# Finer work units, four exponential buffers and a 128-row sample bias in a streaming encoder layer

## The diff under test

- The unit `at` becomes two, `sc` (scores and exponentials) and `sm` (sums), each with its own place in the order. The exponentials have four buffers instead of two; the two new ones are the buffers of the middle part's normalised rows.
- The gating units and the follow-up of each head leave the middle stream for streams of their own, "gate" and "head"; so does the load of a tile's x, "load". The transposed head output moves from rows 8 to 11 of the work buffer to rows 0 to 3.
- The bias of the sample scores, a product over 2 rows, gets 128 rows, of which 126 are zero.
- The durations by which units are ordered are changed.
- In `weigh` four multiplications on VectorE become two of twice the width.

```diff
-Q0, GT0, AT0, U0 = 0, 4, 8, 8
+Q0, GT0, AT0, U0 = 0, 4, 0, 8
-MIX = (8, 9, 10, 11, 4, 5, 6, 7)
+MIX = (0, 1, 2, 3, 4, 5, 6, 7)
-    return 2 if t in FAST else 1
+    return BEHIND[t in FAST][t % NQ > 0]
+BEHIND = ((1, 1), (2, 2))
-        units += [("xf", after)] + dn(1, after)
+        units += ([("xf", after)] if after < 2 else []) + dn(1, after)
...
     for i, (h, J) in enumerate(steps):
-        units.append(("at", t, i))
-        for _ in range(2 if t == ORDER[0] else 1):
-            if gate:
-                units.append(gate.pop(0))
-        if h > 0:
-            units += [(late, t, h - 1) for late in FOLLOW[(t % NQ > 0) + 2 * (t in FAST)].get(J, ())]
-    units += [("at", t, len(steps) + j) for j in range(behind(t))]
-    units += [("af", t, 3), ("as", t, 3), ("ag", t, 3), ("afT", t, 3)]
+        units.append(("sc", t, i))
+        if i >= behind(t):
+            units.append(("sm", t, i - behind(t)))
+    units += [("sm", t, len(steps) - behind(t) + j) for j in range(behind(t))]
...
+def gate_units(t):
+    units = [("ga", t)] + [u for b in range(4) for u in (("gb", t, b), ("mix", t, b))]
+    if t == ORDER[0]:
+        units += [("qbd", SMP), ("ga", SMP), ("sn", 0), ("gb", SMP, 0), ("sp", 0), ("mix", SMP, 0)]
+        units += [(k, b) for b in range(1, NSMP) for k in ("sn", "sp")]
+    return units
+
+def head_units(t):
+    return [(k, t, h) for h in range(4) for k in ("af", "as", "ag", "afT")]
...
-MM5, MM2, MM1, TR = 0.217, 0.109, 0.085, 0.065
-ACT5, DVE5, POW = 0.62, 0.70, 1.3
+BACKLOG = 0.7
+MM5, MM2, MM1, TR = 0.216, 0.109, 0.057, 0.056
+ACT5, DVE5, POW = 0.60, 0.69, 1.13
...
     if k == "xf" and u[1] > 1:
-        return Work([("lnb", 3, u[1] - 2, b) for b in range(4)])
+        return Work([("y", u[1] - 2)])
...
     if k == "af":
-        return Work([("O", t, u[2])], 0.0, [("DVE", 3.6, ("ao", t, u[2]))])
+        return Work([("O", t, u[2])], 0.0, [("DVE", 3.2, ("ao", t, u[2]))])
...
     if k == "ss":
         n = u[1]
-        return Work([("kv", n), ("qbS",), pace(n)] + ..., 0.72, [("ACT", ACT5, ("sE", n))], [("D", None, ("sE", n))])
+        return Work([("kv", n), ("qbS",), pace(n)] + ..., 0.45, [("ACT", ACT5, ("sE", n))], [("D", None, ("sE", n))])
     if k == "sv":
         n = u[1]
-        return Work([("sE", n)] + ..., 0.8, [("PE", 0.0, ("sPV", n)), ("DVE", 1.1, ("sac", n))], [("D", None, ("sac", n))])
+        return Work([("sE", n)] + ..., 0.45, [("PE", 0.0, ("sPV", n)), ("DVE", 1.1, ("sac", n))], [("D", None, ("sac", n))])
...
         if work.ops and not work.pe:
-            t = max(t, self.free.get(work.ops[0][0], 0.0))
+            t = max(t, self.free.get(work.ops[0][0], 0.0) - BACKLOG)
...
+        elif u[0] == "lnb" and u[1] == 3 and u[2] < LAST and u[3] == 3:
+            self.done[("y", u[2])] = self.at(u) + 8.0
...
     streams = {
+        "load": [("load", t, ("xf", t)) for t in ORDER[2:]],
         "norm": [("norm", p, u) for p in places for u in norm_units(p)],
         "smp": [("smp", 0, u) for u in sample_units()],
         "mid": [("mid", p, u) for p in places if tile(p) is not None for u in mid_units(tile(p))],
+        "gate": [("gate", t, u) for t in ORDER for u in gate_units(t)],
+        "head": [("head", t, u) for t in ORDER for u in head_units(t)],
...
-        for rank, name in enumerate(("norm", "mid", "smp", "mem", "dense")):
+        for rank, name in enumerate(("load", "norm", "head", "mid", "gate", "smp", "mem", "dense")):
...
-        biasL = sb("biasL", [2, 160], BF16)
-        biasR = sb("biasR", [2, 512], BF16)
+        biasL = sb("biasL", [128, 160], BF16)
+        biasR = sb("biasR", [128, 512], BF16)
...
-        Pt = [[Pj[j][:, m, :] for j in range(2)] for m in range(2)]
+        Pj += [xn[1][j][:, :].rearrange("p (m t) -> p m t", t=TT) for j in range(2)]
+        Pt = [[Pj[j][:, m, :] for j in range(4)] for m in range(2)]
...
-            def attention(t, i):
-                if t in FAST:
-                    sums(t, i - 2)
-                    scores(t, i)
-                else:
-                    scores(t, i)
-                    sums(t, i - 1)
...
-                        op = e.matmul(o_bank[k][:, c:c + 129], lhsT=Pt[m][J % 2][:, qb * 128:(qb + 1) * 128], rhs=vS[:, J, h, :],
+                        op = e.matmul(o_bank[k][:, c:c + 129], lhsT=Pt[m][J % 4][:, qb * 128:(qb + 1) * 128], rhs=vS[:, J, h, :],
...
-                P = Pj[J % 2]
+                P = Pj[J % 4]
...
-                for b in range(4):
-                    op = e.tensor_scalar(out=av[:, b, :], in0=o(1, b), scalar1=rz[:, 4 + b:5 + b], scalar2=None, op0=ALU.mult)
+                for k, c in ((6, 129), (7, 0)):
+                    b = 2 * (k - 6)
+                    op = e.tensor_tensor(out=av[:, b:b + 2, :], in0=PS[k][:, c:c + 258].rearrange("p (b n) -> p b n", n=129)[:, :, 0:128],
+                                         in1=rz[:, 4 + b:6 + b].unsqueeze(2).to_broadcast([128, 2, 128]), op=ALU.mult)
...
-            e.dma_start(out=biasL[:, :], in_=bl_d).then_inc(*M.landed("biasl"))
-            e.dma_start(out=biasR[:, :], in_=br_d).then_inc(*M.landed("biasl", ("biasl",)))
+            e.memset(biasL[:, :], 0.0)
+            e.memset(biasR[:, :], 0.0).then_inc(*M.inc("sample_p", ("bias0",)))
+            pool.wait_ge("bias0")
+            e.dma_start(out=biasL[0:2, :], in_=bl_d).then_inc(*M.landed("biasl"))
+            e.dma_start(out=biasR[0:2, :], in_=br_d).then_inc(*M.landed("biasl", ("biasl",)))
```

More of the change, by code:

```diff
@@ L220, in mid_units @@
     units += [(k, v, j) for k in ("wg_", "wu_") for j in range(2) for v in with_sample(t)]
[L221 to L224, removed]
     steps = attn_steps(t)
     for i, (h, J) in enumerate(steps):
-        units.append(("at", t, i))
-        for _ in range(2 if t == ORDER[0] else 1):
-            if gate:
-                units.append(gate.pop(0))
-        if h > 0:
-            units += [(late, t, h - 1) for late in FOLLOW[(t % NQ > 0) + 2 * (t in FAST)].get(J, ())]
-    units += [("at", t, len(steps) + j) for j in range(behind(t))]
-    units += [("af", t, 3), ("as", t, 3), ("ag", t, 3), ("afT", t, 3)]
-    assert not gate
+        units.append(("sc", t, i))
+        if i >= behind(t):
+            units.append(("sm", t, i - behind(t)))
+    units += [("sm", t, len(steps) - behind(t) + j) for j in range(behind(t))]
     units += [("out", "wout", t, j) for j in range(4)]
@@ L307, in work_of @@
         s = t == SMP
-        pe = 2 * (TR + 0.01 if s else MM5)
+        pe = 2 * (TR if s else MM5)
         shared = f == 1 and t == ORDER[0]
@@ L327, in work_of @@
             deps += [("mul", f, SMP, fc - 2)] if fc > 1 else []
-            return Work(deps, KC * (TR + 0.01), [("ACT", 0.28, None), ("DVE", 0.3, ("sgm", f, SMP, fc))], [("D", None, ("sgm", f, SMP, fc))], chunk, fc % 2)
-        return Work(deps + [("sgm", f, SMP, fc)], KC * (TR + 0.01), [("DVE", 0.3, ("mul", f, SMP, fc))], [("D", None, ("mul", f, SMP, fc))], chunk, fc % 2)
+            return Work(deps, KC * TR, [("ACT", 0.28, None), ("DVE", 0.3, ("sgm", f, SMP, fc))], [("D", None, ("sgm", f, SMP, fc))], chunk, fc % 2)
+        return Work(deps + [("sgm", f, SMP, fc)], KC * TR, [("DVE", 0.3, ("mul", f, SMP, fc))], [("D", None, ("mul", f, SMP, fc))], chunk, fc % 2)
     if k == "ds":
@@ L385, in work_of @@
     nb = blocks(t)
-    mm5 = TR + 0.01 if s else MM5
+    mm5 = TR if s else MM5
     x1 = ("xn", 0, t, nb - 1)
@@ L420, in work_of @@
         b = u[2]
[L421 to L446, removed]
@@ new lines, in work_of @@
+        return Work([("gb", t, b)] + [("uT", t, g) for g in range(4)], 8 * TR, [("DVE", DVE5, u)], [("F", None, u) if t in FAST else ("M", 4, u)])
+    if k == "sc":
+        Q, i = t % NQ, u[2]
+        h, J = attn_steps(t)[i]
+        n = 4 - max(J - 4 * Q, 0)
+        pieces = (2 if n > 2 else 1) if h == 0 else 1
+        extra = 1 if J >= 4 * Q else 0
+        ops = [("ACT", 0.25 * (pieces + extra) + 0.215 * n, ("E", t, i))]
+        if extra:
+            ops.append(("DVE", 0.4, ("P", t, i)))
+        return Work([("qT", t, h), ("kT", t, h // 2)], 0.2 + 0.0535 * n, ops, [("P", None, ("E", t, i))] if t in FAST else [("M", 3, ("E", t, i)), ("M", 4, ("E", t, i))])
@@ L447, in work_of @@
+    if k == "sm":
+        Q, i = t % NQ, u[2]
+        h, J = attn_steps(t)[i]
+        deps = [("vS", t, h // 2), ("E", t, i)] + ([("P", t, i)] if J >= 4 * Q else [])
+        return Work(deps, 2 * (4 - max(J - 4 * Q, 0)) * MM1, [("PE", 0.0, ("O", t, h))] if J == 4 * Q + 3 else [],
+                    [("M", 5 + b, ("ao", t, h)) for b in range(3)] if J == 0 else [])
     if k == "af":
-        return Work([("O", t, u[2])], 0.0, [("DVE", 3.6, ("ao", t, u[2]))])
+        return Work([("O", t, u[2])], 0.0, [("DVE", 3.2, ("ao", t, u[2]))])
@@ L484, in work_of @@
         b = u[1]
-        return Work([("kT", t, 0), ("kT", t, 1), ("qbd", t)] + ([("snm", b - 1)] if b else []), 0.45, [("ACT", 0.4, ("snE", b)), ("DVE", 0.6, ("snm", b))],
```

(69 more changed lines are left out.)

2 lines of the change are left out of this document (removed).

## What the kernel has to compute

```python
def trunk_layer(x, k_past, v_past, mem_k, mem_v, layer_idx, p):
    x = post_norm(x, swiglu_half(x, p['ffn1_w_gu'], p['ffn1_w_down']), p['ln1_g'], p['ln1_b'])
    z = x @ p['w_in']                       # q | k | v | gu | gv, 512 columns each
    q, k, v, gu, gv = jnp.split(z, [...], axis=-1)
    # 4 heads, two softmax maps per head, ALiBi, mask by chunks of 64, weights p0 - lam * p1
    a = diff_attention(q, k_all, v_all, q_start, lam)
    a32 = a32 * lax.rsqrt(jnp.mean(jnp.square(a32), axis=-1, keepdims=True) + LN_EPS)
    # v normalised, multiplied by a lower-triangular 128 x 128 matrix per group, times u
    g_out, v_rows = spatial_gating(jax.nn.gelu(gu), jax.nn.gelu(gv), ...)
    x = post_norm(x, jnp.concatenate([a, g_out], axis=-1) @ p['w_out'], p['ln2_g'], p['ln2_b'])
    x = post_norm(x, cross_attention(x, mem_k, mem_v, p['cross_wq'], p['cross_wo']), p['ln3_g'], p['ln3_b'])
    x = post_norm(x, swiglu_half(x, p['ffn2_w_gu'], p['ffn2_w_down']), p['ln4_g'], p['ln4_b'])
    return x, k, v, v_rows
```

## The kernel as it stood

| | |
|---|---|
| median of 3 runs | 3395.28 us (3392.49 to 3420.88) |
| span of the profiled execution, slowest core | 3389.6 us (cores: 3372.1 to 3389.6) |
| PE busy | 3130.3 us (92%), mean granted clock 0.966 |
| DVE busy | 1684.4 us (50%) |
| ACT busy | 1054.0 us (31%) |
| POOL busy | 254.7 us (8%) |
| chain that ended last | PE 79%, DMA 12%, DVE 3%, issue 2%, ACT 2% |

### One profiled run, no edit

One profiled execution on the slowest core, in us unless ns is written; L12 is line 12 of the kernel. 1 busy time (PEld: TensorE's weight loads), 2 busy tenths in 40 slices (PEclk: granted clock), 3 DMA queues, 4 the chain that ended last, 5 costly groups with the idle time before them and its releaser, 6 DMA issues.

```text
span 3389.6 us, 62938 instructions; the slowest of 8 cores (3372.1 to 3389.6 us)
## 1 busy us (share of the span) xinstructions
PE 3130.3 (92%) x23380; PEld 1969.6 (58%) x23380; DVE 1684.4 (50%) x3477; ACT 1054.0 (31%) x1584; POOL 254.7 (8%) x409
## 2 busy tenths in 40 slices
PE   7998878999999998999899999999999988989796
PEld 3655744565646575565756656565665556547455
DVE  3244543565434644445546564457544546344634
ACT  1023143412143224542242331432224322552110
POOL 1011101110000000000011111101000000000000
PEclk9999988999999999999999999999999999999899
DMA  8997977987876555446387988769554453414578
GB/s 166 193 188 172 206 149 150 193 205 213 222 192 178 174 175 149 126 124 201 131 208 189 236 191 217 194 160 219 187 160 151 131 182 125 125 56 149 181 223 269
DMA packets 183504, 598.04 MB, mean 176 GB/s; under 512 B 21794, under 2 KB 35236, under 8 KB 177704
## 3 DMA queue, kind: packets, MB, share of 16 engines
q1 hardware_dynamic: 136872, 457.94, 41.3%
q0 software_dynamic: 46336, 136.08, 25.3%
HBM read 642.57 MB, written 87.43 MB: 215 GB/s over the span
## 4 chain that ended last, share of the span: by engine, by line
PE 79%; DMA 12%; DVE 3%; issue 2%; ACT 2%; SPq 0%; POOL 0%; DVEq 0%; ACTq 0%; POOLq 0%
PE psa L1027 20%; PE psd L1027 11%; PE psa L1074 10%; PE pso L1141 5%; PE psd L1074 5%; PE pso L1129 5%; PE pso L1297 4%; PE pss L1129 3%; PE pss L1141 3%; PE pss L1276 2%; DMA sb_ring<-w_gu 2%; PE pso L1027 2%; DMA scr_dn<-sb_ring 2%; DMA sb_ring<-scr_dn 1%; DMA scr_win<-sb_ring 1%
## 5 line engine op out<-in xcount | busy, mean ns | idle before, releaser
L1027 PE MATMUL psa<-sb_xb,sb_ring 128*128 128x512 bf16 x3512 | 842.3, 382 | 25.2 <-DMA sb_xb<-xpT 17.2
L1074 PE MATMUL psa<-sb_ring,sb_hT 128*128 128x256 bf16 x3608 | 560.6, 274 | 4.9 <-DVE sb_r L1632 1.8
L1027 PEld LDWEIGHTS psa<-sb_xb,sb_ring 128*128 128x128 bf16 x3512 | 332.5, 98 | 385.7 <-issue 39.1
L1027 PE MATMUL psd<-sb_xb,sb_ring 128*128 128x512 bf16 x1848 | 463.3, 384 | 13.9 <-DVE sb_sg L1679 4.3
L1074 PEld LDWEIGHTS psa<-sb_ring,sb_hT 128*128 128x128 bf16 x3608 | 347.8, 98 | 49.1 <-issue 6.8
L1074 PE MATMUL psd<-sb_ring,sb_hT 128*128 128x256 bf16 x1760 | 332.1, 274 | 2.2 <-DMA sb_ring<-scr_dn 2.2
L1613 ACT ACTIVATE sb_P<-pss,sb_alibi 128x512 bf16<-128x512 f32 (+3 forms) x303 | 252.8, 852 | 190.1 <-PE pss L1276 188.5
L1464 ACT ACTIVATE sb_sg<-psa 128x512 f32<-128x512 f32 x221 | 131.8, 597 | 553.1 <-PE psa L1027 552.8
L1027 PEld LDWEIGHTS psd<-sb_xb,sb_ring 128*128 128x128 bf16 x1848 | 174.3, 99 | 208.4 <-issue 35.3
L1679 DVE SCALAR_TENSOR_TENSOR sb_sg<-sb_sg,psa 128x512 f32<-128x512 f32 x221 | 151.6, 687 | 257.8 <-ACT sb_sg L1464 257.4
L1684 DVE TENSOR_TENSOR sb_hT<-psa,sb_sg 128x512 bf16<-128x512 f32 x218 | 150.2, 690 | 114.3 <-PE psa L1027 113.5
(11 more groups left out here) (324 smaller groups left out, 3642.0 us busy)
## 6 DMA issues: line engine op xcount, KB each, us to landing
sb_ring<-scr_gu SPq DMA_DIRECT2D x298, 512.0 KB, 4.4
sb_ring<-scr_dn SPq DMA_DIRECT2D x150, 512.0 KB, 4.7
sb_ring<-w_gu POOLq DMA_DIRECT2D x76, 512.0 KB, 9.2
sb_gb<-lng SPq DMA_DIRECT2D x32, 1024.0 KB, 7.9
sb_ring<-scr_win SPq DMA_DIRECT2D x61, 512.0 KB, 5.8
scr_gu<-sb_ring SPq DMA_DIRECT2D x44, 512.0 KB, 7.7
sb_ring<-w_dn POOLq DMA_DIRECT2D x37, 512.0 KB, 8.5
sb_r<-xp SPq DMA_DIRECT2D x32, 512.0 KB, 7.0
```

Source lines behind the costliest of these rows:

```text
L1027: op = e.matmul(acc["gu"][:, 0:T], lhsT=s[:, c:c + 128], rhs=src[:, kc, 0:T], start=kc == 0, stop=kc == KC - 1)
L1074: op = e.matmul(acc[pr][:, b % 2 * 256:b % 2 * 256 + 256], lhsT=h[:, fc, b * 128:(b + 1) * 128], rhs=s[:, lin % 8 * 256:lin % 8 * 256 + 25 ...
```

## On the chip

Run time went down by 3.1%.

The kernel after takes 3288.6 us (median, 3288.4 to 3292.3) against 3393.9 us before: ratio 0.9686, 95% interval 0.9643 to 0.9730. The forecast was 3338 us; the measured time lies at the lower end of its range, and the gain of 105 us is 1.8 times the 57 us of the forecast.

The account below looks back on a forecast made before the run. TensorE was taken as the bound, busy 3130.3 of 3389.6 us. 3395 - 13 (bias) - 35 (idle) - 10 (clock) = 3337 us; forecast 3338 us, 8 times in 10 between 3288 and 3392.

Parts of the forecast that it names:

- Bound by TensorE: Whole kernel: TensorE is busy 3130.3 us of the 3389.6 us span, leaving about 259 us of idle time to win.
- The bias, 13 us forecast: Sample bias, 2 rows to 128: its weight load can hide behind earlier matmuls, 0.2 us on each of 64 bursts.
- Less idle by 35 us: TensorE's waits for normalised rows and around attention's sums: kept dense units and separate streams cover 35 of 87 + 16 us.
- the chain itself would not get shorter, only covered: Normalisation before the transpositions: the change leaves its chain as long, but dense units kept for it cover some waiting.
- 10 us of clock: TensorE's granted clock, 0.70 and 0.84 in two stretches with normalisation waits: less idling there wins back 10 us.
- The other side, dense units spent too early in each tile: Each of eight tiles meets its normalisation without dense units, 5 to 8 us more each: about 3430 us; slower by over 1% 0.09.

## Review

### Why the prediction was right in direction and short by half

The forecast was 3338 us, 57 us faster; measured were 3288.6 us against 3393.9, 105 us faster (ratio 0.9686, 0.9643 to 0.9730).

**The main cause.** The new order keeps dense work for TensorE where the middle part of a tile normalises its rows. Between 800 and 3000 us TensorE idled 92 us before and 34 after (core 0), and its waits for normalised rows there fell from 45.6 us to none. The runs measured which edits make that order. They are compared by the median core (the median span of a die's four cores), which fell by 100 us, from 3376.6 to 3276.8 us. 12 us are the shape of one small product, the sample bias. The other 88 are the order, but for about 10 us that the four exponential buffers, the row layout, VectorE's cheaper multiplications and one wait of SyncE made when the parts were added up, and that were not run apart.

The order's gain is no single part's. With the new durations alone put into the kernel before, the median core fell from 3376.6 to 3344.3 us; with the old ones put back into the kernel after, it rose from 3276.8 to 3337.2 us. Durations are thus worth 32 us without the rest and 60 us with it. The parts were also added one after another: new durations 32 us; a stream of its own for the x load and the 128-row bias 10; buffers, layout and the rest 10; scores and sums apart 41; gating and head follow-up in streams of their own 6 (all but the first of these steps cross chips and are rough). Taken from the finished kernel one at a time they cost 60 (durations), 39 to 46 (the x load's stream), 21 (scores and sums apart), 12 (bias), 6 (the two other streams) and 6 us (buffers), about 150 in sum for a gain of 100: the parts need one another to pay.

**Bound by TensorE: right.** Before, it was busy 3127 of 3384 us on core 0; after, 3087 of 3286.

**The bias, 13 us forecast: right.** Putting the 2-row product back cost 12 us, ratio to before 0.9725 against 0.9686. The Trainium skill, in "TensorE: Matmul & The Clock Gate", section "Step-by-step: what each phase is for", says that a weight load is pulled ahead of running matmuls when the row groups do not conflict or when it goes to the background buffer, and that the number of rows does not change its own time. The traces agree on the second: the load takes 0.09 us with 2 rows and 0.10 us with 128. On the first they show a load that starts 0.21 us before its product with 128 rows and together with it with 2; which of the two conditions failed with 2 rows, no run shows.

**Less idle by 35 us: right in kind, too small. This is the step that failed.** The forecast took a third of 103 us of waits, those for normalised rows (86.5 us) and those around the sums of attention (16 us), as what dense work could cover. It gave no reason for a third. Idle time fell by 58 us on core 0 (257 to 199). The waits for normalised rows fell by 54 us, from 86.9 to 32.9, and those for a head's result from 12.2 to 5.3. The trace before shows how the 86.9 us were to be divided: 41 us lay in the first 800 us and at the end, and 45.6 us at seven normalisations in the middle, where the dense stream stopped before the last block was transposed. The first part still has 33 us after; the second is gone whole. That the chain itself would not get shorter, only covered, was right: near 2750 us of the kernel after the blocks still come 3.1 us apart (2.8 to 5.7 us before), and TensorE runs down products meanwhile. Against this the start got worse: TensorE's waits there for the down weights from memory grew from 4.6 to 22.7 us, and its idle time in the first 800 us from 100 to 111 us.

**10 us of clock: too small.** On core 0 busy time fell by 41 us for the same 23380 matmuls. 12 us are the bias; the other 28 or so go with the mean granted clock, which rose from 0.967 to 0.976. It rose where the waits vanished, between 800 and 3000 us, from 0.98 to 1.00, and not in the first 800 us (0.94 in both). That the clock makes all of the 28 us was worked out by subtraction, not run.

**In the sum:** forecast 13 + 35 + 10 = 58; found 12 + 58 + 28 = 98 on that core. The term of the idle time was short by 40%, that of the clock by two thirds.

**The other side, dense units spent too early in each tile: did not happen as a whole,** but half changes show that it can go that way in places. The kernel before with the new durations, the 128-row bias and a stream of its own for the x load idled less between 1200 and 1600 us and between 2400 and 2800 us than with the new durations alone (0.3 and 0.8 us instead of 4.7 and 11.4), but 45.6 instead of 21.3 us in the stretch between, 10.7 us of it in one wait for the cross-attention's weights. In sum it gained no more than the bias explains.

**What stays open.** Why the order with the x load's stream runs into waits for weights between 1600 and 2400 us when scores and sums are one unit, and not when they are apart, was measured but not explained. The longest wait for the cross-attention's weights was 9.1 to 10.7 us in each of the three kernels with that stream and with scores and sums together, and 3.1 to 5.3 us where they were apart. The 39 us or more that the stream is worth in the finished kernel rest on two dies. Whether four exponential buffers matter (0 to 12 us) is not settled.

### What to carry to other kernels

- When a fixed order is made by a model of the engines, set its durations from a trace, and do it together with units small enough for the order to use them: here the two gave 32 and 39 us (12 of these from another cause) alone, and 100 together. Judge such parts by taking them from the finished kernel as well as by adding them.
- Where the bounding engine waits on a chain of another engine, list the waits by place before pricing them. Those with other work to run meanwhile can go whole (45.6 us to none in the middle), those at the start and the end stay for the most part (41 us to 33). Work of a second stream between two steps of the chain made some waits longer, but it stood there after the change too and cost nothing, as there was work left to cover it.
- A tiny product with few rows in the midst of full ones can be padded with zeros at no cost to its own time: from 2 to 128 rows here, which gave back 0.19 us for each of 64.

### What the runs showed of the hardware

- A matmul of 2 x 512 lasts as long as one of 128 x 512 (384 and 379 ns in the records), yet with 2 rows it cost 0.19 us more: its weights load when it starts, not 0.21 us before. About half of the 0.19 us lies behind it: the next product starts 0.31 us after it instead of 0.22.
- The scores of attention (64 rows among 128) look alike: in the kernel before the weight load behind such a product had in many places 0.23 us of idle ahead of it that waits for nothing shown (near 1001 and 1003 us of core 1, for example). No run padded these.
- Behind a long wait TensorE ran at the lower of its two clocks: the eight transpositions of a block took 0.61 us ahead of the 5.12 us wait near 2850 us of the kernel before and 1.01 us behind it. The granted clock was 1.00 from 2843 to 2848 us, with TensorE busy all the time, and 0.50 (1.2 GHz) from 2853 to 2858 us.
